# FFN1 in two phases, with the down projection as seven whole-K Strassen products

**Trace summary.** How to read it: one execution, slowest core, us unless ns; L and a number is a source line. 1 busy time by engine, 2 the same in 40 slices (tenths; PEclk the granted TensorE clock), 3 DMA queues, 4 the chain that set the end, 5 groups by cost and what they waited for, 6 DMA issues and landing times.

```text
span 985.7 us, 15433 instructions; the slowest of 8 cores (981.5 to 985.7 us)
## 1 busy us (share of the span) xinstructions
PE 923.9 (94%) x6333; PEld 872.7 (89%) x6333; DVE 629.6 (64%) x864; ACT 376.8 (38%) x564; POOL 343.1 (35%) x226
## 2 busy tenths in 40 slices
PE   1778999999999999999999999999989989989996
PEld 1678999999999999999999999999979967657785
DVE  4998656646556565465655555657567946449984
ACT  4443323224132231332322414223324455468672
POOL 2985331422324223232133232423136720035442
PEclk9889999999999999999999999999989989999998
DMA  9002111211112111110121111211322244559990
GB/s 255 12 1 86 44 43 44 86 44 44 43 44 86 37 52 44 43 65 22 50 80 44 44 44 43 86 43 44 101 90 77 76 173 171 193 192 314 324 340 22
DMA packets 18790, 89.88 MB, mean 91 GB/s; under 512 B 4472, under 2 KB 6048, under 8 KB 9760
## 3 DMA queue, kind: packets, MB, share of 16 engines
q1 hardware_dynamic: 18688, 88.88, 26.5%
q0 software_dynamic: 32, 0.01, 0.0%
HBM read 88.35 MB, written 0.54 MB: 90 GB/s over the span
## 4 chain that ended last, share of the span: by engine, by line
PE 74%; DVE 13%; DMA 3%; ACT 3%; issue 2%; POOL 1%; POOLq 0%; ACTq 0%; DVEq 0%
PE ps L648 23%; PE ps L649 23%; PE ps L650 23%; DVE lo L1696 4%; DMA raw<-in_w_slabs_dram 3%; DVE x_lo L1429 2%; DVE n_f L1542 2%; PE ps L957 1%; POOL sumsq L1814 1%; DVE w_lo L1437 1%; ACT hi L1312 1%; PE ps L972 1%; DVE c_split L1465 1%; DVE c L1448 1%; DVE h_g L1721 1%
## 5 line engine op out<-in xcount | busy, mean ns | idle before, releaser
L648 PE MATMUL ps<-x_hi,w_hi 128*128 128x260 f32 x1232 | 354.0, 287 | 16.4 <-DVE x_lo L1429 8.6
L649 PE MATMUL ps<-x_lo,w_hi 128*128 128x260 f32 x1232 | 351.6, 285 | 0.0
L650 PE MATMUL ps<-x_hi,w_lo 128*128 128x260 f32 x1232 | 350.6, 285 | 0.0
L648 PEld LDWEIGHTS ps<-x_hi,w_hi 128*128 128x128 f32 x1232 | 234.9, 191 | 21.9 <-issue 8.4
L1784 POOL TENSOR_TENSOR w_sum<-w_raw 128x512 f32<-128x512 f32 x110 | 155.1, 1420 | 274.2 <-DVE w_lo L1437 250.5
L650 PEld LDWEIGHTS ps<-x_hi,w_lo 128*128 128x128 f32 x1232 | 235.1, 191 | 0.0
L649 PEld LDWEIGHTS ps<-x_lo,w_hi 128*128 128x128 f32 x1232 | 234.7, 191 | 0.1
L1453 DVE SCALAR_TENSOR_TENSOR h<-ps,h 128x352 f32<-128x352 f32 (+1 forms) x264 | 135.9, 518 | 88.0 <-PE ps L650 85.5
L1448 DVE TENSOR_TENSOR c<-c,ps 128x520 f32<-128x520 f32 x176 | 118.1, 691 | 104.1 <-PE ps L650 90.3
L648 PE MATMUL ps<-c_split,d_hi 128*128 128x352 f32 (+1 forms) x480 | 155.1, 323 | 3.9 <-DVE h L1453 3.9
L650 PE MATMUL ps<-c_split,d_lo 128*128 128x352 f32 (+1 forms) x480 | 154.9, 323 | 0.0
(11 more groups left out here) (220 smaller groups left out, 1122.0 us busy)
## 6 DMA issues: line engine op xcount, KB each, us to landing
raw<-in_w_slabs_dram SPq DMA_DIRECT2D x33, 1024.0 KB, 9.7
d_raw<-in_w_down_dram SPq DMA_DIRECT2D x11, 1024.0 KB, 4.8
w_raw<-in_w_gate_dram SPq DMA_DIRECT2D x10, 1024.0 KB, 4.8
w_raw<-in_w_up_dram SPq DMA_DIRECT2D x10, 1024.0 KB, 4.8
h<-in_x_cols_dram SPq DMA_DIRECT2D x8, 520.0 KB, 11.2
w_o_sb<-in_w_o_dram SPq DMA_DIRECT2D x1, 4096.0 KB, 15.6
w_qa_sb<-in_w_qa_dram SPq DMA_DIRECT2D x1, 2048.0 KB, 8.3
w_raw<-in_w_gate_dram SPq DMA_DIRECT2D x2, 512.0 KB, 12.7
```

The costliest lines, as they stand in the source:

```text
L648: pe.matmul(o, wh, xh, start=first, stop=False)
L649: pe.matmul(o, wh, xl, start=False, stop=False)
L650: return pe.matmul(o, wl, xh, start=False, stop=last)
```

**Starting point.**

| | us |
|---|---|
| time, median of 3 | 1000.24 |
| lowest and highest time | 995.09, 1004.38 |
| span of the profiled execution, slowest core | 985.7 |
| spans of the eight cores | 981.5 to 985.7 |
| TensorE (PE) busy | 923.9 (94%) |
| VectorE (DVE) busy | 629.6 (64%) |
| ScalarE (ACT) busy | 376.8 (38%) |
| GpSimd (POOL) busy | 343.1 (35%) |

**Reference program.**

```python
def swiglu(x, wg, wu, wd):
    return (jax.nn.silu(x @ wg) * (x @ wu)) @ wd
...
h = concat(meta_tokens, x)                       # 16 + 1024 tokens, D_MODEL = 1024
h = h + 0.5 * swiglu(rmsnorm(h, g_ffn1), w1_gate, w1_up, w1_down)   # D_FF = 2816
n = rmsnorm(h, g_mix)
proj = n @ w_in                                  # queries, keys, values, latents
out_a, out_b = swa_mixer(...), mla_mixer(...)    # sliding window and latent attention
h = h + concat(out_a, out_b) @ w_o
h = h + 0.5 * swiglu(rmsnorm(h, g_ffn2), w2_gate, w2_up, w2_down)
return rmsnorm(h, g_final)[:, N_META:]
```

**Modification.** Gate and up of all eleven groups now come first. After each group the hidden activation's seven Strassen operands, each 128 x 520 (blocks of it, or sums and differences of two blocks), are written to a tensor in DRAM. Then come seven down products of Strassen, each summed over all of K in the eight PSUM banks: a unit is one or two groups of K, there are six units in a product, and `h` is updated once or twice per bank pair at the end of a product. Each unit loads its half blocks of the down weights (two of them where the product needs a sum or a difference, which GpSimd forms) and its activation operand, and splits both into high and low again. The second RMSNorm works in two halves of 520 tokens, and the first half starts during the last product. The core of the diff:

```diff
-STEPS = [("M", 0, _x, _m) for _m in PRODUCTS for _x in range(2)]
-for _g in range(1, GROUPS):
-    _gate, _up = ([("M", _g, _x, _m) for _m in PRODUCTS] for _x in range(2))
-    _down = [("D", _g - 1, None, _b) for _b in range(4)]
-    STEPS += _gate + _up + _down if _g == GROUPS - 1 else _gate + _down + _up
-
-LOADS = list(dict.fromkeys([_s[:3] for _s in STEPS] + [("D", GROUPS - 1, None)]))
-LAST_OF = {_s[:3]: _i for _i, _s in enumerate(STEPS)}
+STEPS = [(0, _x, _m) for _m in PRODUCTS for _x in range(2)]
+for _g in range(1, GROUPS - 1):
+    STEPS += [(_g, _x, _m) for _x in range(2) for _m in PRODUCTS]
+STEPS += [(GROUPS - 1, _x, _m) for _m in PRODUCTS for _x in range(2)]
+
+LOADS = list(dict.fromkeys([_s[:2] for _s in STEPS]))
+LAST_OF = {_s[:2]: _i for _i, _s in enumerate(STEPS)}
+LAST = len(STEPS) - 2 * len(PRODUCTS)
...
+DOWN = (4, 2, 5, 7, 1, 6, 3)
+DOWN_TARGETS = {m: [(c, 0.5 * sign) for c, sign in COPIES.get(m, ())]
+                + [(c, 0.5 if op == ALU.add else -0.5) for c, op in ADDS.get(m, ())] for m in PRODUCTS}
+PAIRS = [(0, 1), (2, 3), (4, 5), (6, 7), (8,), (9, 10)]
+NU = len(PAIRS)
+UNITS = NU * len(DOWN)
+LATE_ACT = NU - 1
+A2_ORDER = [0, 1, 2, 3, 4, NU, NU + 1, NU + 2, LATE_ACT] + list(range(NU + 3, UNITS))
+A2_AT = {n: i for i, n in enumerate(A2_ORDER)}
+ACT_SLOT = {4: 0, 7: 1, 1: 2, 6: 3, 2: 4, 3: 5, 5: 6}
...
-        c_split = [sb(f"c_split{k}", [P, 2, T], F32R, at=a) for k, a in enumerate(c_places)]
+        act_sums = [sb(f"act_sums{k}", [P, 4, HT], at=a) for k, a in enumerate(c_places)]
...
+        d_at = [x_at[2], c_places[0], c_places[1], after_raw]
+        ND = len(d_at)
+        d_hi = [sb(f"d_hi{k}", [P, 2, D // 2], F32R, at=a) for k, a in enumerate(d_at)]
+        d_lo = [sb(f"d_lo{k}", [P, 2, D // 2], F32R, at=a + 4 * D) for k, a in enumerate(d_at)]
+        d_in = [sb(f"d_in{k}", [P, 2, D // 2], at=a + 4 * D) for k, a in enumerate(d_at)]
+        d_two = [sb(f"d_two{k}", [P, 2, D // 2], at=raw_at[0] + 4 * D * k) for k in range(4)]
+        a_at = [[x_at[4], x_at[4] + x_bytes, x_at[5], x_at[5] + x_bytes, x_at[7], x_at[7] + x_bytes // 2],
+                [x_at[1], x_at[1] + x_bytes, x_at[6], x_at[6] + x_bytes, x_at[3], x_at[3] + x_bytes]]
+        a_hi = [[sb(f"a_hi{k}{u}", [P, len(p), HT], F32R, at=a_at[k][u]) for u, p in enumerate(PAIRS)] for k in range(2)]
+        a_lo = [[sb(f"a_lo{k}{u}", [P, len(p), HT], F32R, at=a_at[k][u] + 4 * HT * len(p)) for u, p in enumerate(PAIRS)] for k in range(2)]
+        a_in = [[sb(f"a_in{k}{u}", [P, len(p), HT], at=a_at[k][u] + 4 * HT * len(p)) for u, p in enumerate(PAIRS)] for k in range(2)]
...
+        act_dram = nc.dram_tensor("act_dram", [GROUPS, P, len(PRODUCTS), HT], F32)
...
+            def store(g):
+
+                sp.wait_ge(s_act_sum, ACT_SUM0 + 5 * (g + 1))
+                sums, acts = act_sums[c_place(g, 0)], c_f32[c_place(g, 1)]
+                sp.dma_start(act_dram[g, :, 0:4, :], sums[:]).then_inc(s_stored[g % 2], 16)
+                sp.dma_start(act_dram[g, :, 4:6, :], acts[:, 0, :].rearrange("p (a n) -> p a n", a=2)).then_inc(s_stored[g % 2], 16)
+                sp.dma_start(act_dram[g, :, 6, :], acts[:, 1, HT:]).then_inc(s_stored[g % 2], 16)
+
+            def down_weights(n):
+
+                m, gs, r, u = down_unit(n)
+                for part, (i, k) in enumerate(W_PARTS[m][:2]):
+                    src = t["w1_down"][gs[0]:gs[-1] + 1, :, k, i * 512:(i + 1) * 512].rearrange("g p d -> p g d")
+                    if part == 0:
+                        sp.dma_start(d_in[n % ND][:, 0:len(gs), :], src).then_inc(s_d_in[n % ND], 16)
+                    else:
+                        e = two_parts_before(n)
+                        if e >= 4:
+                            sp.wait_ge(s_d_sum, e - 3)
+                        sp.dma_start(d_two[e % 4][:, 0:len(gs), :], src).then_inc(s_d_two[e % 4], 16)
+
+            def hidden_in(n):
+
+                m, gs, r, u = down_unit(n)
+                src = act_dram[gs[0]:gs[-1] + 1, :, ACT_SLOT[m], :].rearrange("g p t -> p g t")
+                if n == NU + LATE_ACT:
+                    sp.wait_ge(s_a_hi, A_SPLIT0 + A2_AT[LATE_ACT] + 1)
+                sp.dma_start(a_in[r % 2][u][:], src).then_inc(s_a_in[u], 16)
...
+                if k % 2:
+                    store(LOADS[k][0] - 1)
+            wait_stored(sp, 7)
+            wait_stored(sp, 8)
+            sp.wait_ge(s_mm, LAST + 4)
+            down_weights(0)
+            hidden_in(0)
+            hidden_in(1)
+            sp.wait_ge(s_mm, LAST + 6)
+            hidden_in(2)
+            hidden_in(3)
+            wait_stored(sp, 9)
+            down_weights(1)
+            down_weights(2)
+            sp.wait_ge(s_mm, LAST + 8)
+            hidden_in(4)
+            sp.wait_ge(s_mm, len(STEPS))
+            for n in range(UNITS):
+                if n:
+                    wait_unit(sp, n - 1)
+                if n + 3 < UNITS:
+                    down_weights(n + 3)
+                if n + NU < UNITS:
+                    hidden_in(n + NU)
+                if n == 1:
+                    store(GROUPS - 1)
+                if n == 2:
+                    wait_stored(sp, GROUPS - 1)
+                    hidden_in(LATE_ACT)
+                if n == UNITS - 4:
+                    sp.dma_start(hot[:], t["hot"][:, :]).then_inc(s_hot, 16)
+                    sp.dma_start(rel[:], t["rel_bias"][:, :]).then_inc(s_hot, 16)
+                    sp.dma_start(w_cq[:], t["w_cq"][:, :, :]).then_inc(s_cq_in, 16)
+                    sp.dma_start(w_kv[:], t["w_kv"][:, :, :]).then_inc(s_kv_in, 16)
+                    sp.dma_start(wl_raw[:], t["w_latent"][:, :, :]).then_inc(s_wl_in, 16)
+            sp.wait_ge(s_down, DOWN_DONE)
...
-            def down_unit(u, g, wh, wl, j):
-
-                c0, w = PIECES[j]
-                if u >= 4:
-                    pe.wait_ge(s_dadd, u - 3)
-                ah, al = c_split[c_place(g, 0)], c_split[c_place(g, 1)]
-                for i in range(2):
-                    m = mm3(ps[:, down_bank(u), 0:w], wh[:, i, :], wl[:, i, :], ah[:, i, c0:c0 + w], al[:, i, c0:c0 + w], i == 0, i == 1)
-                m.then_inc(s_dmm, 1)
-
-            def down(s):
-
-                _, g, _, q = STEPS[s]
-                if q == 0:
-                    pe.wait_ge(s_alo, 2 * (g + 1))
-                pe.wait_ge(s_d_lo, counts["down_lows"][s])
-                for u, d, j in units_of(s):
-                    if u % UNITS == 2:
-                        n = next(n for n in range(counts["mm"][s] - 1, 0, -1) if n % 3 == 2)
-                        pe.wait_ge(s_copy, counts["copies"][M_STEPS[n]])
-                        pe.wait_ge(s_add, counts["adds"][M_STEPS[n]])
-                    cols = slice((d % 2) * P, (d % 2 + 1) * P)
-                    down_unit(u, g, d_hi[s % SLOTS][:, :, cols], d_lo[s % SLOTS][:, :, cols], j)
...
+            def down(n):
+
+                m, gs, r, u = down_unit(n)
+                pe.wait_ge(s_d_lo, n + 1)
+                pe.wait_ge(s_a_lo, A_SPLIT0 + A2_AT[n] + 1)
+                first, last = u == 0, u == NU - 1
+                norm_first = n == UNITS - NU
+                for pair in ((0, 1), (2, 3)):
+                    for k, d in ([(k, d) for d in (1, 0) for k in range(len(gs))] if norm_first and pair[0] == 0
+                                 else [(k, d) for k in range(len(gs)) for d in pair]):
+                        if first and k == 0 and r:
+                            pe.wait_ge(s_drain, DRAIN0 + 4 * (r - 1) + d + 1)
+                            if norm_first and d == 0:
+                                pe.wait_ge(s_std, 1)
+                        elif first and k == 0 and d:
+                            pe.wait_ge(s_copy, counts["copies"][len(STEPS) - 4 + d])
+                            pe.wait_ge(s_add, counts["adds"][len(STEPS) - 4 + d])
+                        rows = slice(d * P, (d + 1) * P)
+                        for q in range(2):
+                            cols = slice(q * HP, (q + 1) * HP)
+                            mm = mm3(ps[:, down_bank[d] + q, 0:HP], d_hi[n % ND][:, k, rows], d_lo[n % ND][:, k, rows],
+                                     a_hi[r % 2][u][:, k, cols], a_lo[r % 2][u][:, k, cols],
+                                     first and k == 0, last and k == len(gs) - 1)
+                        if last and k == len(gs) - 1:
+                            mm.then_inc(s_down, 1)
+                if not last:
+                    mm.then_inc(s_unit, 1)
...
+                if m == 2 and g >= 1 + (x == 0) and (g, x) != (GROUPS - 1, 1):
+                    wait_stored(act, g - 2 + x)
...
+            def down_high(n):
+
+                m, gs, r, u = down_unit(n)
+                if two_part(n):
+                    act.wait_ge(s_d_sum, two_parts_before(n) + 1)
+                else:
+                    act.wait_ge(s_d_in[n % ND], D_IN0 + 16 * (n // ND + 1))
+                k = len(gs)
```

(228 more changed lines are left out.)

381 lines of the change are left out of this document (146 added, 235 removed).

**Effect.** Slower: a run takes 4.0% more time than it did.

The kernel with the change takes 1036.59 us against 1002.31 us for the kernel before in the same comparison: a ratio of 1.040, with a 95% interval of 1.033 to 1.047. I had forecast 963 us. The profiled executions had spans of 985.7 us before and 1035.0 us after. Ratios leave out the executions in which cores 0 to 3 or cores 4 to 7 ran slower at a lower granted clock, while times in us are medians of all executions; in the series of the first four experiments cores 0 to 3 ran so every time, with the kernel before too (0.92 against 0.97), so it has no ratio and its rows are those of cores 4 to 7.

What follows compares the result with a forecast made beforehand. FFN1 was taken to be bound by TensorE. The terms -31.7 - 9.2 - 4 + 5 gave -40 us, from 1000.2 to 960; 3 us for partial waits made 963 us, range 948 to 986.

Steps and rivals of the forecast that it cites:

- Fewer columns on TensorE: Down projection in FFN1: columns fall from 549,120 to 480,480, saving 31.7 us at 0.4615 ns each on TensorE's path.
- Draining and new edges for 5 us: Down phase: six product boundaries where banks wait for draining, together with stores gating activation buffers, cost 5 us.
- The stores, put in the same 5 us: Activation stores that gate the reuse of its buffers: priced within the 5 us for new edges.
- The stall before the last down group, 9.2 us to be gained: Before the last down group: TensorE's 6.7 us wait and about 2.5 us lost at half speed would go.
- The chain behind FFN1, 4 us shorter: After FFN1: half the second norm is done within the last product, shortening the serial chain by perhaps 4 us.
- The loads just fit: DMA in five two-part products: 273 GB/s needed, about 290 available in the mean, so it just fits.
- 3 us for partial waits: Down phase: 3 us added because the DMA loads fit with little to spare, moving 960 to 963 us.
- The strongest rival: Five products' loads: only 200 GB/s per core, 218 us instead of 158, time about 1020 us; slower by over 1%: 0.05.

Runs made afterwards that it cites:

- the first four experiments: Edits to the changed kernel: update of `h` first, 1019.69 us; fewer second-half weight loads, 1039.75 us; both, 1013.9 us; update first without activation stores, 994.76 us.

**Why the prediction was wrong.**

**The main cause.** The kernel became slower because VectorE, which works through its program in order, had the update of `h` queued behind the split of weights that were still on their way. That update frees the PSUM banks, and all eight banks belong to the running product, so TensorE had no other work: it waited 40.2 us in five waits on the profiled core, 40.4 us in the median core. With the update moved ahead of those splits, and nothing else changed, the time went from 1.044 to 1.005 of the kernel before (medians 1040.15 and 1002.17 us), and the wait from 39.7 to 5.4 us on core 0. The Trainium skill, Perfetto Trace Analysis, section "Tensor Engine Instruction (MATMUL, LD_WEIGHTS)", says that VectorE, ScalarE and GpSimd take their instructions strictly first in, first out; the trace agrees, as VectorE stood idle for 3.54 us at a split, the last 2.7 us of them after the last matmul into the banks that the eight updates behind it were to free.

**Fewer columns on TensorE: right.** The step said that the down projection loses 68,640 columns and that this saves 31.7 us. Inside a product the rate held: a unit of 48 matmuls took 5.7 to 5.8 us, 0.12 us for each of 260 columns, so the 1848 down matmuls cost about 222 us where they are not interrupted. The phase took 283.0 us in the median core.

**Draining and new edges for 5 us: wrong, and the step that failed.** The step put 5 us, with no working, on all six product boundaries, where the banks wait for draining, and on the stores of the activation. It had the right places and a price far too low: the wait for draining alone was 40.4 us. At the boundaries I took it that the drain follows the product at once, and did not read what VectorE's program puts ahead of it: the split of a unit whose weights are asked for one pair and one single group earlier, 8.7 us before the product ends. What followed that request was a load of 7.4 us, a sum of 2.4 us on GpSimd, a high part of 1.1 us and two low parts of 4.0 us together, some 15 us, and so the drain started 6.6 us after the product's last matmul. That one of these units is a single group shortens the lead, since it is over in 2.9 us. The sixth boundary, whose next product needs no sum of weights, was on the profiled core the only one at which TensorE did not wait for the drain.

**The stores, put in the same 5 us: wrong in size.** The stores hold the buffers that the next copies of ScalarE need (36.1 us of ScalarE's waits, nine times), and a load of the stored activation held ScalarE for 12.8 us just ahead of the down phase, with the last gate and up splits queued behind it: one wait of 11.5 us on TensorE. TensorE's waits for the low part of the gate and up weights were 20.7 us on the profiled core, 5.5 us before the change. With the update ahead and the stores left out the down phase began at 498.3 us, against 525.2 us with the update ahead alone (medians of cores 4 to 7 in one series) and 514.5 us with the change as it was: 16 to 27 us.

**The stall before the last down group, 9.2 us to be gained: misread, and not gained.** The step said that TensorE had stood for 6.7 us behind the low part of the activation and then lost 2.5 us at half speed. The 6.7 us are the length of two instructions on VectorE, and TensorE still worked during the first 3 us of them. Its own row in the kernel before says 3.9 us:

```profile
725.92 0.66 PE L648 MATMUL ps<-c_split,d_hi 128*128 128x352 f32 x1 [3.89 <-DVE h L1453]
```

So 6.4 us were to be had. And what it waited for was an update of `h`, queued on VectorE behind these two splits: the trace before the change already held the mechanism that later cost 40 us. That old wait went away, and the wait of 11.5 us at the new phase boundary took its place. The step said that the first units would be loaded and split while gate and up run. They were, but from a place in ScalarE's queue where they made gate and up wait.

**The chain behind FFN1, 4 us shorter: the direction right, the price left out.** From the last down matmul to the end: 224.2 us before, 220.1 us after, medians of eight cores. That the median fits is luck, since it lies between two groups: 215.4 to 217.0 us on four cores at a granted clock of 1.00 in that stretch, and 223.2 to 225.9 us on four at 0.87 to 0.89. At the full clock the chain is 7 to 9 us shorter. But the step put nothing on what the early half of the norm costs within the down phase. Its squares on ScalarE wait for GpSimd's additions, and the split of the last weights of the sixth product stood behind them: TensorE waited 5.6 us there on seven of eight cores. With the update ahead it still did (5.6 us on seven cores, 5.0 us on one), and on core 0 that unit took 14.4 us where others take 5.8 us, 27 of its matmuls at a granted clock of 0.50. This is read from the chain of waits; no run took the squares out.

**The loads just fit: right in the rate, too cheap in time.** The step worked out 273 GB/s for a product whose weights have two halves, took some 290 GB/s to be had (the view of the kernel's start that it read has a mean of 284 GB/s), and added 3 us for partial waits. The profile shows 286 GB/s with TensorE never idle in a stretch of 15 us inside such a product. The strongest rival, that eight cores would get only 200 GB/s each, gave a time on the right side (1020 us) for the wrong reason: the mean over most of the down phase was 198 GB/s on core 4 because the requests stop while TensorE waits. With 26 of the 30 second halves of the weights left unloaded the wait for the update was still 24.1 us on core 4, and it would have gone if the rate of the loads had been the main cause; with the order mended as well, the same saving took 9.6 us off the down phase (244.8 to 235.2 us on cores 4 to 7). These loads are a second cause, not the main one.

**The idle time has a price of its own.** After a wait of 8.0 us TensorE's granted clock was 0.50 for 3 us, 14 matmuls 0.21 us apart instead of 0.12 us, some 1.3 us more at each boundary. After the wait of 4.2 us ahead of the sixth boundary it was 0.50 for 5.9 us. The prediction counted the lower clock only as something to win back.

**The sum, redone.** Before the change the last down matmul came at 760.0 us in the median core. The forecast has it 41 us earlier (31.7 and 9.2), at 719 us, so the down phase of 222 us had to start at 497 us. Measured: an end at 797.5 us, 78 us later. The start came at 514.5 us, 17 us late, and without the stores it came at 498.3 us. The phase took 283.0 instead of 222 us: 61 us, of which the update moved ahead recovers 38 us (245.2 us in the median of eight cores). Of the 23 us that are left there, 8.6 us are the unit that waits for the norm (core 0). The rest, some 14 us, lies in the first product and at the boundaries, the lower clock behind each wait included; it was not taken apart.

**Why the kernel with the update ahead is no faster than the kernel before** although it issues fewer columns: the median core of its profiled execution spans 980.7 us, 3 us under the 984.0 us of the kernel before, but the cores spread from 972.9 to 994.8 us, where in the kernel before they lay between 981.5 and 985.7 us, and the metric takes the slowest. The gain of 31.7 us in columns is used up by the first phase, by what is left at the boundaries and by this spread. That the spread comes from the loads was not tested. With the update ahead and the stores left out the profiled spans of cores 4 to 7 have a median of 965 us, where the kernel before spans 988 us on these cores in the same series (median of its executions). So 23 us of the forecast 37 to 40 us show up there; but a kernel without the stores computes its down products from a wrong operand, and no run shows how a right one could be rid of their cost.

**What to carry to other kernels.**

When a product is kept in all banks, the instruction that frees them is the most urgent on its engine: read what stands ahead of it in that engine's program and when the inputs of that work arrive, not only how long it takes itself. Here TensorE waited for only 1.4 us of its own 4.9 us, and the 6.6 us ahead of it are what a mere reordering took away: 38 us over five boundaries. The same holds for work that is moved into another engine's busy stretch, as the squares of the norm were.

A bandwidth sum that fits says nothing of such places; compare the lead of a request (here 8.7 us to the end of the product) with the whole chain behind it, load, sum and splits (here 15 us). When you price a stall, take the idle time in the row of the engine that stood (here 3.9 us) and not the length of what it is said to have waited for (6.7 us). And a buffer that leaves through a store is free only when the store has landed, 7.6 us after it was issued.

**What the runs showed of the hardware.**

The low part of one group's activation, 128 x 520, takes 0.685 us at the least, but took 2.84 us where a sum of GpSimd ran at the same time, and that sum took 3.42 us where others took 2.4 us:

```profile
595.22 2.35 POOL L1927 TENSOR_TENSOR d_in<-d_in,d_two 128x1024 f32<-128x1024 f32 x1 [3.58 <-DMA d_two<-in_w_down_dram]
598.69 3.42 POOL L1927 TENSOR_TENSOR d_in<-d_in,d_two 128x1024 f32<-128x1024 f32 x1 [1.12 <-DMA d_two<-in_w_down_dram]
```

The Trainium skill, SBUF — State Buffer, section "Who interferes with whom", says that a VectorE instruction with two inputs in SBUF contends with a GpSimd instruction that reads SBUF; both of these do, and the trace agrees. At this boundary it added about 2 us to what stood ahead of the update. No run separated it.

DMA moved 328 GB/s on the profiled core during the 8 us in which TensorE stood, and nothing in the two stretches of the view behind it, up to 7 us later: the requests follow TensorE's progress, so the mean rate of a stretch with waits is no measure of what the memory can give.
